# An encoder layer with a sparse expert stage: who rounds the first token chunks and the first two weight units

### What does this kernel compute?

```python
def run_trunk(x, emb_ln_g, emb_ln_b, w_in, b_in, ...):
    x = layer_norm(x, emb_ln_g, emb_ln_b)
    ...
def token_mixer(x, w_in, b_in, ...):
    z = x @ w_in + b_in                  # 1024 -> 3584
    q, k, v, u_sg, v_sg, glu_a, glu_g = jnp.split(z, SPLIT_POINTS, axis=-1)
    h = glu_a * jax.nn.sigmoid(glu_g)    # the first units of weights the kernel uses
    ...
```

### What was edited?

- ScalarE writes gain and bias of a chunk, rounded, straight from PSUM to `xT_hi`, for all eight chunks. The plain chunk is no longer written.
- VectorE first takes the bias off the rounded chunk (into `conv`), and then subtracts that from gain times the bank, which gives the remainder.
- The first two weight units are rounded on GpSimd, unit 0 between the roots of tiles 1 and 2, unit 1 after the root of tile 3. Before, unit 0 was rounded on VectorE and unit 1 on ScalarE. VectorE makes both units' remainders ahead of the chunks.
- TensorE makes four products of the identity with constants ahead of the first tiles; nothing reads them.

```diff
 @block.scalar
-        for c in range(DC + 1):
-            if c < DC:
-                if c >= WC:
-                    act.wait_ge(*drained(("x0T", c - WC)))
-                act.wait_ge(*filled(("x0T", c)))
-                act.activation(conv[:, c % WC, :], bank(("x0T", c))[:], ACT.Identity, scale=column(V_EMBG + c),
-                               bias=column(V_EMBB + c)).then_inc(x0T_full, 1)
-            if c % 2:
-                act.wait_ge(x0T_full, c)
-                act.copy(xT_hi[:, c - 1, :], conv[:, (c - 1) % WC, :]).then_inc(x0T_hi_act, 1)
-            if c == 1:
-                cast_hi(1)
+        for c in range(DC):
+            act.wait_ge(*filled(("x0T", c)))
+            act.activation(xT_hi[:, c, :], bank(("x0T", c))[:], ACT.Identity, scale=column(V_EMBG + c),
+                           bias=column(V_EMBB + c)).then_inc(x0T_hi, 1)
+        act.wait_ge(hi_cast, 1)
 @block.vector
-        dve.wait_ge(*raw_there(0))
-        dve.tensor_copy(hi_slot(0), raw_slot(0)).then_inc(first_hi, 1)
         dve.wait_ge(first_hi, 1)
         dve.tensor_tensor(lo_slot(0), raw_slot(0), hi_slot(0).bitcast(F32), ALU.subtract).then_inc(lo_cast, 1)
+        cast_lo(1)
         for c in range(DC):
-            if c % 2:
-                dve.wait_ge(x0T_full, c + 1)
-                dve.tensor_copy(xT_hi[:, c, :], conv[:, c % WC, :]).then_inc(x0T_hi_dve, 1)
-                dve.wait_ge(x0T_hi_dve, c // 2 + 1)
-            else:
-                dve.wait_ge(x0T_hi_act, c // 2 + 1)
-            dve.tensor_tensor(xT_lo[:, c, :], conv[:, c % WC, :], xT_hi[:, c, :].bitcast(F32),
-                              ALU.subtract).then_inc(frees(("x0T", c)), 1)
-            if c == 1:
-                cast_lo(1)
+            dve.wait_ge(x0T_hi, c + 1)
+            dve.tensor_scalar(conv[:, c % WC, :], xT_hi[:, c, :].bitcast(F32), column(V_EMBB + c), None,
+                              ALU.subtract).then_inc(hi_unbiased, 1)
+            dve.wait_ge(hi_unbiased, c + 1)
+            dve.scalar_tensor_tensor(out=xT_lo[:, c, :], in0=bank(("x0T", c))[:], scalar=column(V_EMBG + c),
+                                     in1=conv[:, c % WC, :], op0=ALU.mult, op1=ALU.subtract).then_inc(
+                frees(("x0T", c)), 1)
 @block.gpsimd
-        for t in range(TT):
-            root(0, t)
+        root(0, 0)
+        root(0, 1)
+        pool.wait_ge(*raw_there(0))
+        pool.tensor_copy(hi_slot(0), raw_slot(0)).then_inc(first_hi, 1)
+        root(0, 2)
+        root(0, 3)
+        pool.wait_ge(*raw_there(1))
+        pool.tensor_copy(hi_slot(1), raw_slot(1)).then_inc(hi_cast, 1)
         pool.wait_ge(*drained("vectors"))
 @block.tensor
         pe.wait_ge(const_loaded, 16)
+        for k in range(4):
+            pe.matmul(bank(("x0T", 6))[:], ident, const[:, 0:512], start=True, stop=True)
```

More of the change, by code:

```diff
@@ L366, in encoder_layer @@
     x0_normal = sem("x0_normal")
-    x0T_full = sem("x0T_full")
     x0_stored = sem("x0_stored")
     q_blank = sem("q_blank")
-    x0T_hi_act = sem("x0T_hi_act")
-    x0T_hi_dve = sem("x0T_hi_dve")
+    x0T_hi = sem("x0T_hi")
+    hi_unbiased = sem("hi_unbiased")
     v_stored = sem("v_stored")
```

### Where does the old version spend its time?

One profiled execution on the slowest core, in us unless ns is written; L12 is line 12 of the kernel. 1 busy time (PEld: TensorE's weight loads), 2 busy tenths in 40 slices (PEclk: granted clock), 3 DMA queues, 4 the chain that ended last, 5 costly groups with the idle time before them and its releaser, 6 DMA issues.

```text
span 774.4 us, 10739 instructions
## 1 busy us (share of the span) xinstructions
PE 738.4 (95%) x3564; PEld 611.0 (79%) x3564; DVE 606.8 (78%) x817; ACT 434.0 (56%) x586; POOL 75.4 (10%) x97
## 2 busy tenths in 40 slices
PE   4999999999999999999999979999999999999992
PEld 3888878888888878888888857888888888888881
DVE  5799977766678747443448887999999999999986
ACT  5522235656423246423331547888888888888881
POOL 5000000000000000000011121111111111110315
PEclk9999999999999999999999979999999999999996
DMA  9834557233334451423297487999999999999582
GB/s 299 242 93 114 197 151 204 73 92 110 108 109 115 136 158 58 133 82 109 82 338 291 163 321 247 361 383 384 383 387 383 393 398 383 387 389 377 146 176 112
DMA packets 137490, 175.53 MB, mean 227 GB/s; under 512 B 15418, under 2 KB 75558, under 8 KB 137430
## 3 DMA queue, kind: packets, MB, share of 16 engines
q1 hardware_dynamic: 128896, 154.95, 58.8%
q0 software_dynamic: 7616, 19.34, 8.3%
q10 hardware_dynamic: 934, 0.69, 0.3%
HBM read 164.06 MB, written 19.11 MB: 237 GB/s over the span
## 4 chain that ended last, share of the span: by engine, by line
PE 90%; DVE 5%; ACT 3%; issue 1%; DMA 1%; POOL 0%; DVEq 0%; ACTq 0%; POOLq 0%
PE bank L1879 27%; PE bank L1881 27%; PE bank L1880 27%; PE bank L2171 3%; PE bank L1874 1%; PE bank L2097 1%; PE bank L1943 1%; DVE w_lo L1083 1%; PE bank L1915 1%; PE bank L2136 1%; DMA x_in<-in_x_prompt_dram 1%; ACT probs L773 1%; DVE x L1674 1%; ACT w_hi L721 1%; PE bank L1927 0%
## 5 line engine op out<-in xcount | busy, mean ns | idle before, releaser
L1083 DVE TENSOR_TENSOR w_lo<-raw,w_hi 128x1024 fp32r<-128x1024 f32 x103 | 125.2, 1222 | 77.3 <-ACT w_hi L721 77.1
L721 ACT CAST w_hi<-raw 128x1024 fp32r<-128x1024 f32 x103 | 107.0, 1048 | 101.2 <-PE bank L1881 97.5
L1879 PE MATMUL bank<-xT_hi,w_hi 128*128 128x512 f32 x352 | 138.4, 393 | 3.1 <-DVE xT_lo L1121 1.8
L1881 PE MATMUL bank<-xT_hi,w_lo 128*128 128x512 f32 x352 | 137.1, 389 | 0.0
L1880 PE MATMUL bank<-xT_lo,w_hi 128*128 128x512 f32 x352 | 136.9, 389 | 0.0
L1879 PE MATMUL bank<-w_hi,xgT_hi 128*128 128x512 f32 x198 | 80.2, 405 | 0.9 <-issue 0.9
L1879 PEld LDWEIGHTS bank<-xT_hi,w_hi 128*128 128x128 f32 x352 | 66.1, 188 | 17.7 <-issue 3.5
L1881 PE MATMUL bank<-w_hi,xgT_lo 128*128 128x512 f32 x198 | 77.5, 392 | 0.0
L1880 PE MATMUL bank<-w_lo,xgT_hi 128*128 128x512 f32 x198 | 77.1, 390 | 0.0
L1881 PEld LDWEIGHTS bank<-xT_hi,w_lo 128*128 128x128 f32 x352 | 66.1, 188 | 14.0
L1880 PEld LDWEIGHTS bank<-xT_lo,w_hi 128*128 128x128 f32 x352 | 66.1, 188 | 13.3
(11 more groups left out here) (290 smaller groups left out, 1514.5 us busy)
## 6 DMA issues: line engine op xcount, KB each, us to landing
raw_more<-in_w_e_dram SPq DMA_DIRECT2D x48, 512.0 KB, 5.9
raw<-in_w_e_dram SPq DMA_DIRECT2D x48, 512.0 KB, 6.9
raw_late<-in_w_e_dram SPq DMA_DIRECT2D x48, 512.0 KB, 6.4
raw_rows<-in_w_e_dram SPq DMA_DIRECT2D x48, 512.0 KB, 7.1
raw<-in_w_in_dram SPq DMA_DIRECT2D x28, 512.0 KB, 6.6
raw<-in_w_gate_dram SPq DMA_DIRECT2D x24, 512.0 KB, 3.7
y_scratch<-zeros SPq DMA_DIRECT2D x8, 512.0 KB, 5.4
raw<-in_w_o_dram SPq DMA_DIRECT2D x8, 512.0 KB, 3.8
```

Source lines behind the costliest of these rows:

```text
L721: act.copy(hi_slot(j), raw_slot(j)).then_inc(hi_cast, 1)
L1083: dve.tensor_tensor(lo_slot(j), raw_slot(j), hi_slot(j).bitcast(F32), ALU.subtract).then_inc(lo_cast, 1)
L1879: pe.matmul(out, hi_l, hi_r, start=start, stop=False)
L1881: return pe.matmul(out, lo_l, hi_r, start=False, stop=stop)
```

### How long did it take before?

| | before |
|---|---|
| median of three executions | 775.64 us |
| span of the profiled execution | 774.4 us |
| TensorE products busy | 738.4 us (95%) |
| VectorE busy | 606.8 us (78%) |
| ScalarE busy | 434.0 us (56%) |
| GpSimd busy | 75.4 us (10%) |
| share of the chain that ended last | PE 90%, DVE 5%, ACT 3%, issue 1%, DMA 1% |
| granted TensorE clock, 0 to 30 us | 1.00 |
| remainder of a chunk, VectorE | 0.69 us |
| rounding of a chunk, ScalarE | 0.61 us |
| gain and bias from PSUM, ScalarE, two chunks | 1.45 us |
| products of 512 columns, one after another | 0.23 us each |

### Faster or slower?

The kernel needs nearly the same time, 0.41% more.

The changed kernel takes 779.11 us (median of seven executions, 778.74 to 779.91) against 775.64 us; the ratio is 1.0041, with a 95% interval of 1.0032 to 1.0050. The medians are 3.47 us apart; the ratio, with its interval, stands for 3.2 us (2.5 to 3.9). The spans of the two profiled executions are 2.7 us apart (774.4 and 777.1). In 26 and 23 more executions of the kernel before its medians were 776.43 and 776.68 us, so 3.47 us is likely somewhat more than the loss.

A forecast was written before the change was run, and what follows sets the result against it. The prediction took TensorE's queue of products (90% of the chain of waits) as the bound: first product from 17.87 to about 21.6 us, +3.7, minus 0.3 of bubbles, +3.4, giving 779.0 us, range 777.2 to 781.2.

The forecast's parts named there:

- What would have turned the sign: Head, GpSimd: first weight unit lands before the roots need GpSimd, leaving only 0.7 and 0.3 us gains, 774.7 us; faster 0.06.
- The term of the rounding: GpSimd, between roots 1 and 2: rounding the first weight unit takes an estimated 1.5 us, ending near 15.3 us.
- The bounds: GpSimd rounding between 0.95 us (a fill) and 2.59 us (a two-operand addition), said to give +2.5 to +4.9 us.
- The second unit's remainder: VectorE, ahead of chunk 0: rounds off unit 1 until about 20.0 us, and ends chunk 0 at 21.5.
- the prediction's one cause: Head, GpSimd: waiting for the first weight unit before roots 2 and 3 moves the first product by +3.7 us.
- The good part: Chunk writing and the second unit's remainder: small gains of some 0.7 us and about 0.3 us.
- The first product 0.7 us sooner: Head: ScalarE writes the rounded chunk itself, the separate 0.6 us rounding goes, and the first product comes some 0.7 us sooner.
- 0.3 us of bubbles go, as the second unit's remainder is made ahead: Input projection, after its first product: making the second unit's remainder ahead removes about 0.3 us of later bubbles.
- The spare products run at full clock already, and give nothing.: TensorE, about 5.4 to 9 us: spare products run in an idle stretch at full granted clock and give nothing.
- Almost undiminished to the end.: Whole kernel: what the head loses before the projection's first product comes out at the end almost undiminished.

### Why was the prediction right in the time, and where its steps were off?

The prediction gave 779.0 us, from 775.64 us for the kernel before and +3.4 us; 779.11 us was measured.

**The main cause** is where the head now waits for weights. GpSimd, which makes the reciprocal roots that the token tiles need, was made to wait for the first weight unit between tiles 1 and 2. The unit landed at about 14.05 us. The statistics of tile 2 were ready at 11.09 us, but its root began only at 15.09: 3.0 us later for the transfer and 1.04 us later for the rounding. The last two tiles, normalised by 14.4 us before, were normalised by 18.9. With the two roundings moved to GpSimd in this order, and nothing else of the change, the kernel took 780.23 us, 1.0049 times the time before (interval 1.0033 to 1.0066), a loss as large as that of the whole change, 1.0041. With the roots put first again and VectorE's remainder of the second unit put back behind chunk 1, and all else of the change kept (both waits undone), it took 776.43 us beside 776.68 us for the kernel before, ratio 1.0000 (0.9987 to 1.0012).

**The mechanism, and its size.** The prediction had this mechanism: GpSimd waits for unit 0, the last two roots come late, and with them the normalisation, the chunks and the first product of the projection. It expected that product at 21.6 us, +3.7; it came at 22.14, +4.27. What would have turned the sign, that the unit lands before the roots need GpSimd, did not come: it landed 3.0 us after the root of tile 2 was due. Term by term: rounding a unit on GpSimd, estimated at 1.5 us between two bounds, took 1.04 us. The rounding began at 14.08 instead of 13.8 us; this goes by execution and not by the change, since with the chunk path alone the unit was taken at 14.06 us, and with the whole change but the roots first at 13.78. The root of tile 2, taken as 0.92 us, took 1.42 us (15.09 to 16.51), since its second half took 0.78 instead of 0.27 us while VectorE was making the remainder of unit 0. From the end of the last normalisation to the start of chunk 0 it was 1.00 us, not the 0.61 us of before, as TensorE's clock was at half. The term of the rounding was too large by 0.46 us, and the others were too small by about 1.0 us together. The bounds were not worked out right: putting 0.95 and 2.59 us in place of 1.5 us changes +3.4 us to +2.85 and +4.5 us, and not to the +2.5 and +4.9 us given.

**The clock was left out.** No step of the prediction counted what 4.9 us of idleness does to TensorE. Its granted clock was 0.50 from 16 to 22 us. With the whole change this cost about 0.4 us (the 1.00 instead of 0.61 us above), as what ran at half was mostly the turning of two tiles. With only the roots put first, TensorE idled 3.6 us, its first products ran at half clock until 24.6 us, and from the first of them to the turning of `w_s`, its next work behind the first two weight units, it took 13.28 us instead of 11.77. That kernel still took 778.56 us, ratio 1.0025 (1.0014 to 1.0035).

**The second unit's remainder.** The prediction had VectorE busy with it, ahead of chunk 0, until about 20.0 us, hidden behind the late tiles. It was (19.62 us, and ScalarE wrote chunk 0 until 20.70). But it is a second cause lying in wait. With the roots put first and nothing else undone, the first product came at 19.56 us: the second unit landed at 15.45 us, GpSimd rounded it until 16.97, VectorE made its remainder until 18.22, and only then took chunk 0, which ScalarE had begun to write at 14.98. A reader who took the prediction's one cause for the only one would have expected that kernel at about the old time; the expectation put down for it was 776.4 us, and it was off by 2.2 us. The kernel before with this remainder moved ahead and nothing else was not run.

**The good part.** "The first product 0.7 us sooner": with the chunk path alone it was 0.44 us sooner (17.43 instead of 17.87 us), in an execution whose last tile was normalised 0.28 us later, and the time was the same, ratio 0.9991 (0.9976 to 1.0007). In the whole change it took 2.23 instead of 2.82 us from the start of chunk 0 on ScalarE to the first product, 0.59 us less. "0.3 us of bubbles go, as the second unit's remainder is made ahead": between the first product and the turning of `w_s` the lag shrinks by 0.35 us, from 4.27 to 3.92 us. With GpSimd's reordering alone, where that remainder stays behind chunk 1, this stretch took 11.76 us, as before (11.77).

**"The spare products run at full clock already, and give nothing."** The second half held as far as the timing can tell: 779.31 us without them, 779.11 us with them (ratios 1.0031 and 1.0041, intervals overlapping), and the first product at 22.17 and 22.14 us. The reason given was wrong. The granted clock reads 1.00 for the kernel before from the start, but its first tiles were turned at 421 ns an operation, which is the duration at half clock (the last two tiles of the kernel after took 422 ns with the granted clock at 0.50), and later ones at 273 ns. These are lines of two views of the kernel before, from 9 to 13 us; the column of the granted clock is the third from the right in the first:

```profile
9.00:13.00 4.00, 3.61 (x17) 3.29 (x18) 3.02 (x8) 2.73 (x3) 2.02 (x6) 1.00 1.18 300
L1943 PE MATMUL bank<-const,x_in x15: 421/421/476, 9.4 to 12.9; 128*128 128x128 f32 x15
```

So TensorE did start at half, and the spare products, which ran from 5.86 to 11.2 us and not from 5.4 to 9, did bring the first tiles to 273 ns. It gives nothing because those tiles had time to spare: they were done by 12.7 us, and the late tiles are what the chunks wait for. By the Trainium skill, "TensorE: Matmul & The Clock Gate", section "What's actually happening", the clock of an idle TensorE is 1.2 GHz until activity releases it; these durations agree, and the granted clock's column, 1.00 for the first 13 us, does not show it.

**"Almost undiminished to the end."** In the two profiled executions +3.92 us at 30 us became +2.75 us at GpSimd's last root (764.23 and 766.98 us). 0.7 us went at the start of the experts, where TensorE's clock is at half for some microseconds before and after alike, and the stretch between the first and the third gather took 15.26 us before and 14.57 us after. In the six other traces it took 14.56 to 15.26 us, also 14.57 us in the one with both waits undone and 15.26 us in one with a late head; one execution of each does not tell chance from a relation, and the cause stays open. The medians, 3.47 us apart, show more of the loss than these two traces. Another 0.52 us goes in the experts: 230.52 us from the first to the last write of an expert's output before, 230.00 after. All five kernels with a first product at 19.5 us or later have 230.00 or 230.01, and the three others 230.51 or 230.52. What ties this to the head was not found and stays open.

So the mechanism was right, and that the time was hit to 0.1 us is luck: the head was to lose 3.4 us and lost 3.92 us, of which 3.47 us reached the end by the medians, 3.2 us by the ratio and 2.7 us in the two profiles.

### What carries over to other kernels?

Before giving an idle engine a piece of work that waits for a transfer, look at what stands behind it in that engine's program: here four tiny operations, the roots of the last two tiles, were put behind a 512 KB load. Compare the landing time with the time at which the next item is due: the first of those roots was due at 11.09 us and the load landed at 14.05, so the wait cost 3.0 us and the work itself 1.04 us. When a change has put two waits in front of the same work, undoing one shows only part until the other is undone too (1.0041 times the time before, then 1.0025, then 1.0000), and an idle stretch of TensorE of the length seen here (3.6 us and more) must be counted with the slower clock that follows it.

### What did the runs show of the hardware?

- An operation of VectorE and one of GpSimd can stretch each other. VectorE's bias step took 1.26 us beside a GpSimd rounding and 0.48 us alone. GpSimd's rounding took 1.47 to 1.51 us beside a VectorE subtraction and 1.04 us alone, and its operation on 128x1 elements took 0.78 instead of 0.27 us. The Trainium skill, "SBUF — State Buffer", section "SBUF: two separate sides", describes a port pair shared by the two engines, held for a whole instruction by whichever instruction starts first, if the one of VectorE has two SBUF inputs or is in a 2-port mode. The traces agree in part. In the kernel with the roots first, the rounding started at 15.50 us under a subtraction that ran from 14.85 to 16.07, and it ended at 16.97, 0.90 us after that subtraction. With both waits undone, the bias step started at 15.99 us under a rounding that ran until 16.98, and it ended at 17.25. But in the whole change a GpSimd operation on 128x1 elements ran from 15.09 to 15.63 us, and the subtraction that started under it at 15.15 took 1.22 us, no longer than elsewhere.
- TensorE's granted clock stayed at 1.00 over idle stretches of 1.2, 1.8 and 2.2 us in the head (chunks alone, before, and both waits undone), and fell to half in or behind those of 3.6 us (roots first, with and without the spare products) and 4.9 us (the whole change). It fell within the stretch in one kernel (17.6 us of 15.97 to 19.56) and only after it in the other, without the spare products (20.3 us, with the products running again since 19.55).
- Products of 128x512 came every 0.23 us at full clock and every 0.43 us at half; a turning of 128x128 float32 took 273 and 421 ns.
